# Reordering the opening of a hybrid recurrence and attention block: loads, transposes and affine steps

## The chip, the core and the metric

The kernel runs on one core of one Trainium2 chip. The metric is the device time of one execution in microseconds (us). TensorE is called PE here, VectorE DVE, ScalarE ACT, GpSimd POOL and SyncE SP, as in the profile.

## The reference, cut to what matters

One layer works on `x` (1024 tokens by 1024 columns, float32), conditioned by one vector `c`. The opening is the part that the change touches:

```python
mod = jax.nn.silu(c) @ w_ada[l] + b_ada[l]
shift, scale, gate = jnp.split(mod, 3, axis=-1)
h = rms_norm(x, g_pre[l]) * (1.0 + scale[:, None, :]) + shift[:, None, :]
proj = h @ w_in[l]
hq, hf, hi, hg, dq, dk, dv, dg, ma, mb = jnp.split(proj, split_idx, axis=-1)
...
y = jax.nn.sigmoid(ma) * (o_a @ w_branch_a[l]) + jax.nn.sigmoid(mb) * (o_b @ w_branch_b[l])
x = x + gate[:, None, :] * rms_norm(y @ w_out[l], g_post[l])
```

`o_a` comes from a chunked gated recurrence over four heads, `o_b` from a differential attention of four heads.

## The kernel before

All operands stay float32 in value: each product of the projection is made of three passes, high part by high part, low by high and high by low, where a "high" is a rounded copy (fp32r) and a "low" what the rounding left. So every block of `h` needs a high (`block_high`, ACT), then a low (`block_low`, DVE), and every weight block a high and a low too. After the opening, the projection is computed by a seven-product scheme (M1 to M7) on halves of rows, columns and depth, woven by hand with the recurrence and the attention. The order of every engine is written out; semaphores join the engines.

The opening, up to the 64 "first products" of groups 0 and 1, runs like this. SP issues all the loads on one queue: four tiles of `x` (512 KB each), two weight blocks, four more tiles of `x`, two weight blocks, then `w_ada` in three pieces of eight row blocks (`ada`; pieces 0 and 1 of 256 KB a load, piece 2 of 512 KB), then four weight blocks for the second depth half. ACT squares the eight tiles with a running sum (`square`), DVE and ACT make the root of the mean (`norm`, `root`), and the tiles are multiplied by it (`scale_x`; tiles 0 to 3 on DVE, 4 to 7 on ACT). PE transposes 16 blocks of 128 columns by 512 tokens into PSUM (`x_block`), and ACT copies each out (`x_out`). DVE sums `silu(c)` times `w_ada` piece by piece (`add_ada`, eight additions a piece, each waiting for the one before); PE turns each piece's sum into columns (`mod_columns`), and DVE makes scale and shift of them (`mod_piece`, counted by `s_mod`). ACT then applies scale and shift to each of the 16 blocks in place (`affine`), then the high; DVE makes the low, counted by `s_bl`. A first product of block `kk` waits for its low. POOL makes high and low of the eight weight blocks of groups 0 and 1 (lines 610 and 618): four for the first depth half as soon as they are loaded, four for the second when their ring slots come free with `s_proj`. DVE at last forms the sums of the seven-product scheme (M5, M6, M4, M7; lines 1536 to 1546); the low of M6 (line 1551) opens the stage behind.

Each of the four engines takes its instructions strictly in the written order, so an instruction that waits holds all behind it on its engine.

Of the kernel before, what the change touches and what calls it, by code (L numbers as in the profile page):

```python
# [13 lines left out]
P = 128  # L14
# [88 lines left out]

SLOTS = 2 * STEPS
# [96 lines left out]
def build(nc, x, c, w_ada, b_ada, g_pre, g_post, w_in, lb_logits, hg_norm_gain, lambda_q1, lambda_k1,  # L201
          lambda_q2, lambda_k2, diff_norm_gain, w_branch_a, w_branch_b, w_out, out):
    ctx = ExitStack()
    with ctx:  # L204
# [251 lines left out]
        def _(sp_):  # L456
# [27 lines left out]
            for half in range(2):  # L484
                for t in range(4 * half, 4 * half + 4):
                    sp_.dma_start(x_in[:, t * D:(t + 1) * D], x_v[t * P:(t + 1) * P, :]).then_inc(s_xl[t], 16)
                load_half(half, 0)
            for p, (a, b) in enumerate(PIECES):
                for kk in range(KT):
                    if p == 2 and kk == 0:  # L490
                        sp_.wait_ge(s_acc, KT)
                    sp_.dma_start(ada[p][kk][:, :].rearrange("p (z f) -> p z f", z=2),
                                  w_mod[kk * P:(kk + 1) * P, :, a * P:b * P]).then_inc(s_ada[p % 2][kk // 2], 16)
# [240 lines left out]
        def _(pe):  # L734
# [97 lines left out]
            def x_block(n):  # L832

                half, kk = divmod(n, KT)
                if n == 0:
                    pe.wait_ge(s_xna, 4)
                elif n == KT:
                    pe.wait_ge(s_xnb, 4)
                if n == 7:
                    pe.wait_ge(s_xt, 1)  # L840
                elif n >= 8:
                    pe.wait_ge(s_xt, n - 3 if n < 11 else n - 2)
# [34 lines left out]
            pe.wait_ge(s_xt, KT)  # L877
            for _ in range(2):
                pe.matmul(first_banks[3][0], ident[:, :], sc[:, 0:HALF], start=True, stop=True)
            for kk in range(4):  # L880
                pe.wait_ge(s_bl, kk + 1)
                for j in range(4):
                    if kk == 0:
                        pe.wait_ge(s_wlo, j + 1)
                    first_product(j, 0, 0, kk)
                if kk == 0:
                    mod_columns(1)
                elif kk < 3:
                    for n in range(4):
                        x_block(KT + 4 * (kk - 1) + n)  # L890
            mod_columns(2)
            pe.wait_ge(s_xt, 2 * KT)
            for j in range(4):
                if j == 3:
                    pe.wait_ge(s_mod, len(PIECES))
                for kk in range(4):
                    if j == 0:
                        pe.wait_ge(s_bl, 4 + kk + 1)
                    last = first_product(j, 0, 1, kk)
                last.then_inc(s_proj, 1)  # L900
# [96 lines left out]
        def _(act):  # L997
# [19 lines left out]
            def scale_x(t):  # L1017

                x_t = x_in[:, t * D:(t + 1) * D]
                act.activation(x_t, x_t, ACT.Copy, scale=r_x[:, t:t + 1]).then_inc(s_xnb, 1)  # L1020
# [9 lines left out]
            def affine(e):  # L1030

                kh, th, kk = e // 8, e // 4 % 2, e % 4
                t = part(xq[kh][th], kk)
                act.wait_ge(s_xt, KT * th + 4 * kh + kk + 1)
                act.activation(t, t, ACT.Identity, scale=mod_s[:, 4 * kh + kk:4 * kh + kk + 1],
                               bias=mod_b[:, 4 * kh + kk:4 * kh + kk + 1]).then_inc(s_b, 1)

            def block_high(e):

                kh, th, kk = e // 8, e // 4 % 2, e % 4  # L1040
                act.wait_ge(s_b, e + 1)
                act.activation(part(b_hi[HI_OF[kh][th]], kk), part(xq[kh][th], kk), ACT.Copy).then_inc(s_bh, 1)

            def blocks(e0, e1):

                affine(e0)
                for e in range(e0 + 1, e1):
                    affine(e)
                    block_high(e - 1)
                block_high(e1 - 1)  # L1050
# [11 lines left out]
            for t in range(4, NT):  # L1062
                square(t)
            root(1)
            act.wait_ge(s_rsq, 2)
            for n in range(4):
                x_out(n)
            scale_x(4)
            x_out(4)
            x_out(5)  # L1070
            scale_x(5)
            x_out(6)
            x_out(7)
            act.wait_ge(s_mod, 1)
            blocks(0, 2)
            scale_x(6)
            scale_x(7)
            act.wait_ge(s_mod, 2)
            blocks(2, 4)
            for n in range(KT, KT + 4):  # L1080
                x_out(n)
            blocks(4, 5)
            for n in range(KT + 4, 2 * KT):
                x_out(n)
            blocks(5, 8)
            act.wait_ge(s_mod, 3)
            blocks(8, 16)
# [352 lines left out]
        def _(dve):  # L1440
# [14 lines left out]
            dve.tensor_scalar(gain_a, gain_a, RS_HALF, None, ALU.mult)  # L1455
            dve.tensor_scalar(gain_b, gain_b, (1.0 - LAM_INIT) * RS_HALF, None, ALU.mult).then_inc(s_gain, 1)
# [8 lines left out]
            def scale_x(t):  # L1465

                x_t = x_in[:, t * D:(t + 1) * D]
                dve.tensor_scalar(x_t, x_t, r_x[:, t:t + 1], None, ALU.mult).then_inc(s_xna, 1)
# [32 lines left out]

            norm(0)
            dve.wait_ge(s_rsq, 1)
            for t in range(4):
                scale_x(t)
            norm(1)
            for kk in range(KT):
                add_ada(0, kk)
# [3 lines left out]
            add_ada(1, 2)  # L1512
            add_ada(1, 3)
            block_low(0)
            add_ada(1, 4)
            add_ada(1, 5)
            block_low(1)
            add_ada(1, 6)
            add_ada(1, 7)
            add_ada(2, 0)  # L1520
            mod_piece(1)
            add_ada(2, 1)
            block_low(2)
            add_ada(2, 2)
            block_low(3)
            add_ada(2, 3)
            add_ada(2, 4)
            add_ada(2, 5)
            block_low(4)
            add_ada(2, 6)  # L1530
            add_ada(2, 7)
            mod_piece(2)
            for e in range(5, 8):
                block_low(e)
            for kk in range(4):
                dve.tensor_tensor(part(b_raw[M5], kk), part(xq[0][1], kk), part(xq[0][0], kk), ALU.subtract).then_inc(s_t1, 1)
                block_low(8 + kk)
            dve.wait_ge(s_t1, 4)
            for kk in range(4):
                block_low(12 + kk)  # L1540
            for kk in range(4):
                dve.tensor_tensor(part(b_raw[M6], kk), part(xq[1][1], kk), part(b_raw[M5], kk), ALU.subtract).then_inc(s_t2, 1)
# [387 lines left out]
```

## Time and profile before

| | |
|---|---|
| median of 3 runs | 894.53 us (893.11 to 895.3) |
| the profiled execution | 894.0 us, span 892.0 us |
| start of the first of the 64 first products | 31.48 us |
| start of the last pass of the 48th (the last of tile j = 1) | 71.42 us |
| start of the low of M6 (DVE, line 1551) | 75.06 us |

Times inside the span are counted from its start. The profiled execution's own time is 2.0 us above its span, and 0.5 us below the median.

### The profile page before, as it was taken

How to read it: one execution, taken by the hardware profiler on the slowest of the kernel's cores; microseconds unless marked ns; L12 is line 12 of the kernel's file. 1: busy time of each engine (PE TensorE's matmuls, PEld its weight loads, DVE VectorE, ACT ScalarE, POOL GpSimd, SP SyncE). 2: the span in 40 equal slices, each digit the busy share in tenths (PEclk: the TensorE clock that was granted, in tenths of full speed). 3: DMA queues.
4: the chain of work that ended last, by engine and by line, in shares of the span. 5: the costliest groups of instructions: out<-in, count | busy, mean ns of one | idle time of the engine just before them, and what ended most of it. 6: DMA issues, size and time to landing. Idle time of an engine off the chain costs nothing. (4 is left out here: it accounts for less than half of the span.)

```text
span 892.0 us, 13085 instructions
## 1 busy us (share of the span) xinstructions
PE 843.3 (95%) x4781; PEld 663.6 (74%) x4781; DVE 603.9 (68%) x707; ACT 471.5 (53%) x861; POOL 487.5 (55%) x366
## 2 busy tenths in 40 slices
PE   2899889999999999999999999999999999997997
PEld 2688667777777777776777777778788888885885
DVE  3889984788694988785887957846311355756775
ACT  7686323886344865435955337755554631323443
POOL 6054675355454545554545554566787722239884
PEclk9899899999999999999999999999999999999999
DMA  9914221102110110120120121021212562202222
GB/s 330 336 45 146 68 75 48 49 1 72 48 47 26 48 50 22 48 72 1 48 72 9 41 71 48 1 72 49 71 47 71 190 201 69 73 12 94 95 95 95
DMA packets 75586, 68.11 MB, mean 76 GB/s; under 512 B 3652, under 2 KB 65156, under 8 KB 75524
## 3 DMA queue, kind: packets, MB, share of 16 engines
q1 hardware_dynamic: 75408, 67.25, 23.4%
q8 instruction: 39, 0.64, 0.3%
q14 instruction: 23, 0.19, 0.1%
q10 hardware_dynamic: 116, 0.03, 0.0%
HBM read 58.88 MB, written 8.39 MB: 75 GB/s over the span
## 5 line engine op out<-in xcount | busy, mean ns | idle before, releaser
L618 POOL TENSOR_TENSOR w_lo<-w_raw,w_hi 128x512 fp32r<-128x512 f32 x140 | 193.5, 1383 | 257.6 <-ACT w_hi L1201 256.2
L939 PE MATMUL pj<-b_hi,w_hi 128*128 128x512 f32 x728 | 306.8, 421 | 10.5 <-issue 5.4
L941 PE MATMUL pj<-b_hi,w_lo 128*128 128x512 f32 x728 | 286.3, 393 | 0.0
L940 PE MATMUL pj<-b_lo,w_hi 128*128 128x512 f32 x728 | 285.9, 393 | 0.0
L939 PEld LDWEIGHTS pj<-b_hi,w_hi 128*128 128x128 f32 x728 | 137.7, 189 | 54.7 <-issue 17.1
L941 PEld LDWEIGHTS pj<-b_hi,w_lo 128*128 128x128 f32 x728 | 137.6, 189 | 30.7
L940 PEld LDWEIGHTS pj<-b_lo,w_hi 128*128 128x128 f32 x728 | 138.2, 190 | 26.4 <-issue 3.1
L1201 ACT ACTIVATE w_hi<-w_raw 128x512 fp32r<-128x512 f32 x132 | 82.8, 627 | 63.6 <-PE pj L941 57.5
L599 POOL TENSOR_TENSOR w_raw<-w_raw,w_raw 128x512 f32<-128x512 f32 x66 | 90.8, 1376 | 3.4 <-DMA w_raw<-in_w_in 0.5
L679 POOL TENSOR_TENSOR wb_lo<-wb_raw,wb_hi 128x512 fp32r<-128x512 f32 x16 | 23.2, 1450 | 62.8 <-ACT wb_hi L1271 62.8
L1216 ACT ACTIVATE p<-sp,cols 128x1024 f32<-128x1024 f32 (+7 forms) x64 | 46.8, 737 | 0.8
L696 POOL TENSOR_TENSOR w_lo<-y_all,w_hi 128x512 fp32r<-128x512 f32 x24 | 39.0, 1647 | 13.2 <-ACT w_hi L1367 12.8
L1227 ACT ACTIVATE at<-bx 128x512 f32<-128x512 f32 (+3 forms) x48 | 23.2, 484 | 41.7 <-PE bx L765 41.7
L1603 DVE TENSOR_TENSOR y_all<-pj,snap_a 128x512 f32<-128x512 f32 x8 | 5.5, 692 | 58.4 <-PE pj L941 58.4
L1634 DVE TENSOR_REDUCE cols<-sp 128x2 f32<-128x2048 f32 (+7 forms) x32 | 43.4, 1358 | 1.1
L771 PEld LDWEIGHTS by<-at,va_tok 128*128 128x128 f32 x288 | 36.3, 191 | 10.5 <-issue 8.8
L771 PE MATMUL by<-at,va_tok 128*128 128x128 f32 x288 | 38.0, 277 | 5.1 <-issue 2.9
L1633 DVE TENSOR_TENSOR sp<-sp,causal 128x256 f32<-128x256 f32 x32 | 13.8, 430 | 40.4 <-PE sp L756 40.4
L756 PE MATMUL sp<-dk,dq 64*128 64x512 f32 (+3 forms) x192 | 39.6, 517 | 0.4
L1622 DVE TENSOR_TENSOR q<-q,f 128x512 f32<-128x512 f32 x24 | 24.0, 1000 | 22.8 <-PE by L797 22.8
L1271 ACT ACTIVATE wb_hi<-wb_raw 128x512 fp32r<-128x512 f32 x16 | 10.1, 630 | 53.7 <-PE bx L978 27.2
L599 POOL TENSOR_TENSOR w_sum<-w_raw,w_raw 128x512 f32<-128x512 f32 x22 | 30.0, 1363 | 10.1 <-PE pj L941 8.0
(278 smaller groups left out, 1617.1 us busy)
## 6 DMA issues: line engine op xcount, KB each, us to landing
w_raw<-in_w_in SPq DMA_DIRECT2D x96, 256.0 KB, 4.1
x_in<-in_x SPq DMA_DIRECT2D x8, 512.0 KB, 7.0
ada<-in_w_ada SPq DMA_DIRECT2D x16, 256.0 KB, 7.1
ada<-in_w_ada SPq DMA_DIRECT2D x8, 512.0 KB, 7.6
ada_g<-in_w_ada SPq DMA_DIRECT2D x8, 512.0 KB, 3.7
res<-in_x SPq DMA_DIRECT2D x8, 512.0 KB, 3.9
out_x<-rows_o SPq DMA_DIRECT2D x7, 512.0 KB, 2.9
o_kepta<-oa SPq DMA_DIRECT2D x4, 512.0 KB, 5.8
```

Source lines behind the costliest of these rows:

```text
L599: pool.tensor_tensor(dst[:, :], a[:, :], b[:, :], op).then_inc(s_wsum, 1)
L618: pool.tensor_tensor(w_lo[slot(v)][:, :], raw[:, :], w_hi[slot(v)][:, :].bitcast(F32), ALU.subtract).then_inc(s_wlo, 1)
L696: pool.tensor_tensor(in_four(w_lo[slot(v)][:, :]), raw, in_four(w_hi[slot(v)][:, :].bitcast(F32)), ALU.subtract).then_inc(s_wlo, 1)
L756: last = pe.matmul(sp[:, m, c0:c1_], dq[rows, i * P:(i + 1) * P], dk[rows, c0:c1_], start=True, stop=True)
L771: last = pe.matmul(by[:, 0:P], va_tok[:, kk * P:(kk + 1) * P], at[:, kk * P:(kk + 1) * P], start=(kk == 0), stop=(kk == i))
L939: pe.matmul(bank[:, :], wh, part(b_hi[m], kk), start=(fresh and kk == 0), stop=False, skip_group_check=True)
L940: pe.matmul(bank[:, :], wh, part(b_lo[m], kk), start=False, stop=False, skip_group_check=True)
L941: last = pe.matmul(bank[:, :], wl, part(b_hi[m], kk), start=False, stop=(kk == 3), skip_group_check=True)
L1201: act.activation(w_hi[slot(v)][:, :], raw[:, :], ACT.Copy).then_inc(s_whj, 1)
L1216: act.activation(dst[:, 0:w], sp[:, m, 0:w], ACT.Exp, bias=nm[:, 2 * (i % 2) + m:2 * (i % 2) + m + 1], scale=0.125, accum_out=den[:, 2 * ( ...
L1622: dve.tensor_tensor(qv, qv, pairs[:, :, 0:1].to_broadcast(shape), ALU.mult)
L1634: dve.reduce_max(mx[:, 0:2], sp[:, :, 0:w], AX_X).then_inc(s_max, 1)
```

## The change

It changes the order of the opening and the engines of some of its steps; nothing is computed otherwise.

- SP: tiles 0 to 3 of `x`, piece 0 of `w_ada`, two weight blocks, two loads of piece 1, two weight blocks, the rest of piece 1, then tiles 4 to 7 of `x`, piece 2, and the other weights as before.
- PE: three matrix products on zeros and `mod_columns(0)` come first, then only four transposed blocks; the other twelve stand among the first products. The blocks use other PSUM banks (`XT_BANKS`).
- ACT: scales tiles 0 to 3 in place of tiles 4 to 7. For six blocks (0, 1 and 4 to 7) one instruction takes the block out of PSUM and applies scale and shift (`x_out_affine`). The squares of tiles 4 to 7 come later.
- DVE: scales tiles 4 to 7, applies scale and shift to the ten other blocks (`affine`), and its additions of piece 0 start ahead of `norm(0)`.

The core of the diff:

```diff
+DVE_AFFINE = [2, 3] + list(range(8, 16))
-        XT_BANKS = [0, 1, 2, 3, 4, 5, 6, 0, 4, 5, 6, 4, 5, 6, 4, 5]
+        XT_BANKS = [4, 5, 6, 3, 4, 5, 4, 5, 4, 5, 6, 6, 6, 6, 6, 6]
...
+            for t in range(4):
+                load_x(t)
+            for kk in range(KT):
+                load_ada(0, kk)
+            load_half(0, 0)
+            load_ada(1, 0)
+            load_ada(1, 1)
+            load_half(1, 0)
+            for kk in range(2, KT):
+                load_ada(1, kk)
+            for t in range(4, NT):
+                load_x(t)
+            sp_.wait_ge(s_acc, KT)
+            for kk in range(KT):
+                load_ada(2, kk)
...
-            for n in range(KT):
-                x_block(n)
             pe.wait_ge(s_const, N_CONST)
+            pe.wait_ge(s_acc, 2)
+            for _ in range(3):
+                pe.matmul(first_banks[0][0], ident[:, :], sc[:, 0:HALF], start=True, stop=True)
             pe.wait_ge(s_vec, 1)
             mod_columns(0)
+            for n in range(4):
+                x_block(n)
             for kk in range(4):
                 pe.wait_ge(s_bl, kk + 1)
                 for j in range(4):
                     if kk == 0:
                         pe.wait_ge(s_wlo, j + 1)
+                        if j == 2:
+                            x_block(4)
+                            x_block(5)
+                        if j == 3:
+                            pe.wait_ge(s_xt, 4)
                     first_product(j, 0, 0, kk)
                 if kk == 0:
                     mod_columns(1)
+                if kk == 2:
+                    x_block(6)
+                    x_block(7)
+            for n in range(KT, KT + 3):
+                x_block(n)
+            for kk in range(4):
+                pe.wait_ge(s_bl, 4 + kk + 1)
+                for j in range(2):
+                    if kk == 0:
+                        pe.wait_ge(s_xt, KT + j + 1)
+                    last = first_product(j, 0, 1, kk)
+                    if kk == 3:
+                        last.then_inc(s_proj, 1)
+                x_block(KT + 3 + kk)
+            x_block(2 * KT - 1)
             pe.wait_ge(s_xt, 2 * KT)
+            for j in (2, 3):
                 if j == 3:
                     pe.wait_ge(s_mod, len(PIECES))
                 for kk in range(4):
+                    if j == 2 and kk == 2:
+                        mod_columns(2)
                     last = first_product(j, 0, 1, kk)
                 last.then_inc(s_proj, 1)
...
+            def x_out_affine(e):
+                th, kk = divmod(e, 4)
+                n = KT * th + kk
+                act.wait_ge(s_xtr, n + 1)
+                act.wait_ge(s_mod, kk // 2 + 1)
+                act.activation(part(xq[0][th], kk), xt_bank[n], ACT.Identity, scale=mod_s[:, kk:kk + 1],
+                               bias=mod_b[:, kk:kk + 1]).then_inc(s_xt, 1)
...
+            for t in range(4):
+                scale_x(t)
+            for e in range(2):
+                x_out_affine(e)
+                block_high(e)
+            for n in range(2, 6):
+                x_out(n)
+            square(4)
+            square(5)
+            block_high(2)
+            block_high(3)
+            square(6)
+            square(7)
             root(1)
             x_out(6)
             x_out(7)
+            for e in range(4, 8):
+                x_out_affine(e)
+                block_high(e)
             for n in range(KT + 4, 2 * KT):
                 x_out(n)
+            for e in range(8, 16):
+                block_high(e)
...
+            def affine(e):
+                kh, th, kk = e // 8, e // 4 % 2, e % 4
+                t = part(xq[kh][th], kk)
+                dve.wait_ge(s_xt, KT * th + 4 * kh + kk + 1)
+                dve.wait_ge(s_mod, 2 if kh == 0 else 3)
+                dve.tensor_scalar(t, t, mod_s[:, 4 * kh + kk:4 * kh + kk + 1], mod_b[:, 4 * kh + kk:4 * kh + kk + 1],
+                                  ALU.mult, ALU.add).then_inc(s_b, 1)
...
+            for kk in range(3):
+                add_ada(0, kk)
             norm(0)
+            for kk in range(3, KT):
                 add_ada(0, kk)
             add_ada(1, 0)
             add_ada(1, 1)
             mod_piece(0)
             add_ada(1, 2)
+            block_low(0)
             add_ada(1, 3)
             block_low(1)
+            for kk in range(4, KT):
+                add_ada(1, kk)
+            dve.tensor_scalar(gain_a, gain_a, RS_HALF, None, ALU.mult)
+            dve.tensor_scalar(gain_b, gain_b, (1.0 - LAM_INIT) * RS_HALF, None, ALU.mult).then_inc(s_gain, 1)
+            mod_piece(1)
+            affine(2)
+            affine(3)
+            block_low(2)
+            block_low(3)
             add_ada(2, 0)
+            norm(1)
+            dve.wait_ge(s_rsq, 2)
+            for t in range(4, NT):
+                scale_x(t)
             add_ada(2, 1)
             add_ada(2, 2)
+            for e in range(4, 8):
+                block_low(e)
+                add_ada(2, e - 1)
             add_ada(2, 7)
+            for kk in range(4):
+                sum_5(kk)
             mod_piece(2)
+            for e in range(8, 12):
+                affine(e)
             for kk in range(4):
                 block_low(8 + kk)
+                affine(12 + kk)
             for kk in range(4):
                 block_low(12 + kk)
+                sum_6(kk)
```

## Rows read from the trace of the kernel before

**Rows 1.** The profile page, busy us, share and instructions of each engine over the whole span.

```profile
PE 843.3 (95%) x4781; PEld 663.6 (74%) x4781; DVE 603.9 (68%) x707; ACT 471.5 (53%) x861; POOL 487.5 (55%) x366
```

**Rows 2.** Busy time by stretch (us), granted PE clock, DMA share, GB/s.

```profile
0.00:8.00 8.00, 0.00 (x0) 0.00 (x0) 0.00 (x0) 4.28 (x6) 6.68 (x28) 1.00 0.76 274
...
16.00:24.00 8.00, 6.25 (x32) 6.01 (x32) 5.62 (x9) 7.00 (x13) 3.71 (x4) 1.00 1.11 344
...
28.00:32.00 4.00, 4.00 (x8) 1.73 (x8) 3.02 (x6) 3.33 (x5) 0.00 (x0) 0.52 1.06 379
...
90.00:120.00 30.00, 26.17 (x182) 20.82 (x181) 28.23 (x31) 8.13 (x14) 19.62 (x11) 0.89 0.29 88
```

**Rows 3.** The timeline of the opening (start us, us, engine, line).

```profile
13.55 2.74 DVE L1468 TENSOR_SCALAR x_in<-x_in,cols 128x1024 f32<-128x1024 f32 x4 [1.13 <-ACT cols L1015]
...
20.56 5.69 DVE L1480 SCALAR_TENSOR_TENSOR acc<-ada,cols,acc 128x512 f32<-128x512 f32 x7
...
26.39 1.84 PE L857 MATMUL sp<-ones,acc 128*128 128x1 f32 x8 [3.79 <-DVE acc L1480]
...
31.48 0.66 PE L868 MATMUL by<-b_hi,w_hi 128*128 128x512 f32 x1
...
36.27 0.16 DVE L1489 SCALAR_TENSOR_TENSOR cols<-cols 128x2 f32<-128x2 f32 x1
...
50.37 1.89 DVE L1499 TENSOR_TENSOR b_lo<-xq,b_hi 128x512 fp32r<-128x512 f32 x3
```

**Rows 4.** Instructions by line and form, first 76 us (count, busy us, mean ns).

```profile
L1480 DVE SCALAR_TENSOR_TENSOR acc<-ada,cols,acc 128x1024 f32<-128x1024 f32 x7 | 9.0, 1281 | 0.2
...
L1008 ACT ACTIVATE sq_x<-x_in 128x1024 f32<-128x1024 f32 x8 | 8.4, 1053 | 0.5
...
L1020 ACT ACTIVATE x_in<-x_in,cols 128x1024 f32<-128x1024 f32 x4 | 4.5, 1159 | 0.0
...
L1026 ACT ACTIVATE xq<-pj 128x512 f32<-128x512 f32 x5 | 3.0, 606 | 1.1 <-PE pj L844 1.1
...
L1035 ACT ACTIVATE xq<-xq,cols 128x512 f32<-128x512 f32 x16 | 12.6, 811 | 7.2 <-DVE cols L1489 7.2
...
L1042 ACT ACTIVATE b_hi<-xq 128x512 fp32r<-128x512 f32 x16 | 9.5, 622 | 0.0
```

**Rows 5.** The timeline, POOL beside DVE in the opening.

```profile
9.50 0.61 POOL L610 CAST w_hi<-w_raw 128x512 fp32r<-128x512 f32 x1 [1.92 <-DMA w_raw<-in_w_in]
...
18.97 1.27 POOL L618 TENSOR_TENSOR w_lo<-w_raw,w_hi 128x512 fp32r<-128x512 f32 x1
...
19.04 1.48 DVE L1477 TENSOR_SCALAR acc<-ada,cols 128x512 f32<-128x512 f32 x1
...
26.17 0.48 DVE L1477 TENSOR_SCALAR acc<-ada,cols 128x512 f32<-128x512 f32 x1
```

**Rows 6.** The timeline, POOL beside DVE at the second weight half.

```profile
53.52 4.03 POOL L610 CAST w_hi<-w_raw 128x512 fp32r<-128x512 f32 x1 [33.28 <-PE bx L870]
...
60.88 1.78 DVE L1499 TENSOR_TENSOR b_lo<-xq,b_hi 128x512 fp32r<-128x512 f32 x1
...
62.06 1.07 POOL L610 CAST w_hi<-w_raw 128x512 fp32r<-128x512 f32 x1
...
62.59 5.52 DVE L1542 TENSOR_TENSOR b_raw<-xq,b_raw 128x512 f32<-128x512 f32 x4
...
65.93 1.62 POOL L618 TENSOR_TENSOR w_lo<-w_raw,w_hi 128x512 fp32r<-128x512 f32 x1
```

**Rows 7.** The timeline at the end of the opening.

```profile
68.70 0.39 PE L870 MATMUL bx<-b_hi,w_lo 128*128 128x512 f32 x1
...
71.36 2.28 DVE L1546 TENSOR_TENSOR b_raw<-xq,xq 128x2048 f32<-128x2048 f32 x1
...
71.42 0.39 PE L870 MATMUL pj<-b_hi,w_lo 128*128 128x512 f32 x1
...
75.06 2.29 DVE L1551 TENSOR_TENSOR b_lo<-b_raw,b_hi 128x2048 fp32r<-128x2048 f32 x1 [1.42 <-ACT b_hi L1098]
```

More of the change, by code:

```diff
@@ L483, in _, with load_x, load_ada @@
             w_mod = w_ada[0, :, 0:2 * D].rearrange("k (z f) -> k z f", z=2)
[L484 to L493, printed above, removed]
+            def load_x(t):
+                sp_.dma_start(x_in[:, t * D:(t + 1) * D], x_v[t * P:(t + 1) * P, :]).then_inc(s_xl[t], 16)
+            def load_ada(p, kk):
+                a, b = PIECES[p]
+                sp_.dma_start(ada[p][kk][:, :].rearrange("p (z f) -> p z f", z=2),
+                              w_mod[kk * P:(kk + 1) * P, :, a * P:b * P]).then_inc(s_ada[p % 2][kk // 2], 16)
+            for t in range(4):
[13 more added lines that the diff above has]
+                load_ada(2, kk)
             for half in range(2):
@@ L838, in x_block @@
                     pe.wait_ge(s_xnb, 4)
[L839 to L842, printed above, removed]
+                taken = [e for e in range(n) if XT_BANKS[e] == XT_BANKS[n]]
+                if taken:
+                    pe.wait_ge(s_xt, taken[-1] + 1)
                 for t in range(4):
@@ L1028, in _ @@
             HI_OF = ((M1, M7), (M2, M3))
[L1030 to L1036, printed above, removed]
+            def x_out_affine(e):
[5 more added lines that the diff above has]
+                               bias=mod_b[:, kk:kk + 1]).then_inc(s_xt, 1)
             def block_high(e):
                 kh, th, kk = e // 8, e // 4 % 2, e % 4
-                act.wait_ge(s_b, e + 1)
+                if e in DVE_AFFINE:
+                    act.wait_ge(s_b, DVE_AFFINE.index(e) + 1)
+                else:
+                    act.wait_ge(s_xt, KT * th + kk + 1)
                 act.activation(part(b_hi[HI_OF[kh][th]], kk), part(xq[kh][th], kk), ACT.Copy).then_inc(s_bh, 1)
[L1044 to L1050, printed above, removed]
             square(0)
@@ L1061, in _ @@
             root(0)
[L1062 to L1071 removed]
+            act.wait_ge(s_rsq, 1)
+            for t in range(4):
[11 more added lines that the diff above has]
+            square(7)
+            root(1)
             x_out(6)
             x_out(7)
[L1074 to L1082, printed above, removed]
+            for e in range(4, 8):
+                x_out_affine(e)
+                block_high(e)
             for n in range(KT + 4, 2 * KT):
                 x_out(n)
[L1085 to L1087 removed]
+            for e in range(8, 16):
+                block_high(e)
             def first_out(j, th):
@@ L1500, in block_low, with sum_5, sum_6 @@
                                   ALU.subtract).then_inc(s_bl, 1)
-            norm(0)
[L1503 to L1507, printed above, removed]
+            def affine(e):
[5 more added lines that the diff above has]
+                                  ALU.mult, ALU.add).then_inc(s_b, 1)
+            def sum_5(kk):
+                dve.tensor_tensor(part(b_raw[M5], kk), part(xq[0][1], kk), part(xq[0][0], kk), ALU.subtract).then_inc(s_t1, 1)
+            def sum_6(kk):
+                dve.wait_ge(s_t1, kk + 1)
+                dve.wait_ge(s_b, DVE_AFFINE.index(12 + kk) + 1)
+                dve.tensor_tensor(part(b_raw[M6], kk), part(xq[1][1], kk), part(b_raw[M5], kk), ALU.subtract).then_inc(s_t2, 1)
+            for kk in range(3):
+                add_ada(0, kk)
+            norm(0)
+            for kk in range(3, KT):
                 add_ada(0, kk)
```

35 lines of the change are left out of this document (2 added, 33 removed).

## The prediction

> **What bounds the kernel now.** The page first: PE is busy 95% of the span [rows 1], so PE work that can start earlier, with everything behind it following, shortens the kernel, and the opening is where PE waits. The stretches show it: PE does nothing in the first 8 us, then runs at half clock (0.52) between 28 and 32 us [rows 2]. The timeline says what it waits for: the first product starts at 31.48, 3.7 us after the first columns were made (26.39, after 3.79 us without work) [rows 3]. From there to the end of the 48th product at 71.42 + 0.39 = 71.8 PE has hardly a gap; four products take 71.42 - 68.70 = 2.72 us, 0.68 each [rows 7].
>
> The second thing to see is DVE. It carries 24 additions, 16 lows and the sums of the opening; its last sum ends at 73.64, and the low of M6 then waits 1.42 us for ACT's high and starts at 75.06 [rows 7]. Behind that, between 90 and 120 us, DVE is busy 28.23 of 30 us, more than PE (26.17) [rows 2]. So a shift of the opening's end, either way, is passed on whole: the stage behind has no slack on DVE. The question is how early PE's 48th product, and the low of M6 behind it, can come.
>
> The third is POOL beside DVE. An addition's first product of 128x512 takes 0.48 us alone (26.17) but 1.48 at 19.04, where a POOL low ran from 18.97 to 20.24: DVE stood until POOL had finished [rows 5]. At 62.59 four sums take 5.52 us with POOL's casts and lows of two weight blocks between them [rows 6]; lows without POOL come 0.63 apart (1.89 for three) [rows 3], so four such would be 2.5 and two weight blocks cost DVE 3.0 us: 1.5 each. One row says otherwise: the cast at 53.52 lasted 4.03 us, standing behind DVE's lows and sums, and cost DVE nothing [rows 6]. Before, the first four weight blocks met DVE mostly idle; the other four met it busy.
>
> **The change part by part.** *Loads.* Bytes and issues are the same; their order differs. By 8 us 2.19 MB are in (274 GB/s), after that some 0.349 MB a us (the stretch gives 344 to 379) [rows 2]; the first weight block, at 2.36 MB, should be in at 8.5 and was used at 9.50 [rows 5], so I add 1.0. Then the first two loads of piece 0 (2.62 MB: 0.43 MB or 1.2 us after 8.0, and 1.0) are usable at 10.3, all of piece 0 (4.19) at 14.8, weight blocks at 15.5, 16.3, 18.5 and 19.3, piece 1 between 17.8 and 23.8, tiles 4 to 7 of x at 25 to 29. Piece 2 queues behind them on SP with its wait for piece 0's sums, which are done before SP comes to it: nothing.
>
> *Additions of piece 0.* 0.48 + 7 x 0.81 (7 in 5.69 [rows 3]), plus 0.4 for the norm now between them: 10.3 to 16.9, against 26.25 before. ACT's scaling of tiles 0 to 3, 4 x 1.16 [rows 4] from 13.5, ends at 18.2, where DVE took 2.74 [rows 3]; the additions cover it, since the blocks are needed only when the columns are. The three products on zeros stand behind a wait for two additions and end before the columns are due: nothing.
>
> *To the second modulation piece.* From 16.1, when the first weight block has landed, DVE has to do before the second low: addition 0.81, two of piece 1 1.3, mod_piece 0.35, two more additions 1.6, two lows 1.26: 5.3 us. POOL has four weight blocks in the same stretch, 4 x 1.5 = 6.0. Together the second low ends at 27.4 (without POOL at 23.7: there DVE waits for loads and for ACT's highs). Four additions (3.2), PE's columns (1.84 at half clock [rows 3], so 0.92) and mod_piece: 32.1, against 36.27 + 0.16 = 36.43 before [rows 3]. The first product starts at 24.3, 7 us earlier, but the columns of piece 1 stand in front of block 1 on PE, so the lead is 4.3 us here.
>
> *To the scaled second half.* A chain of DVE and ACT: affine on DVE 0.45, two highs 1.14, two squares with their sums 2.5 [rows 4], norm 0.4, root 0.25, four tiles on DVE 2.74, hand-offs 0.4: 7.9, to 40.0. PE meanwhile makes blocks 1 to 3 and two transposed blocks (9.1 us, to 40.7). The affine of 128x512 on DVE isn't in the trace; between 0.34 (half of a 1024 column scaling, 2.74 / 4 / 2 [rows 3]) and 0.81 (an addition); 0.45, near the 0.48 of the other single-input product [rows 5]. For ten that is -1 to +4 us of DVE. The combined copy and affine of ACT lies between 0.61 and 0.81 [rows 4]; 0.8. ACT is rid of ten affines of 0.81, but ACT ends no wait from here on, so that gains nothing.
>
> *To the third piece.* Two additions of 1024 (1.3 each [rows 4]) to 42.6, as ACT's first high is ready; four lows and four additions 7.7, the last addition 1.3, four sums 2.5: 54.3. Now the fifth and sixth weight blocks come, freed as PE ends j = 0 and 1: 3.0; mod_piece: 57.7. PE's new waits for its banks (each transposed block after ACT has emptied the bank for it: some 1.1 us a return trip, two of them after the eighth low at 49.2) bring j = 2 to 52.8 and the third columns to 57.3, no later than this mod_piece, so they cost nothing while DVE is so late, and are the bound when it isn't (first rival).
>
> *To the end.* Eight affines 3.6, eight lows 5.0, three sums 1.9, and POOL's last two weight blocks with the first sum of the next group (3.0 + 1.2): the 16th low ends at 72.4; before it ended at 62.66 [rows 6], and PE had 4 us in hand over it. Now PE waits for it: 0.68 + 2.72 more, 75.8 against 71.8. DVE's last sum ends near 77.7, inside the high that ACT makes after PE. **Sum: +4.0 us** against the execution's own 894.0 (span 892.0 and 2.0 outside), which is 0.5 below the median. I predict 898.2.
>
> The row against which this hangs is the cast at 53.52. The Trainium skill (GPSIMD Engine Reference, Key points) says that POOL shares its memory interfaces with DVE and contends with DVE instructions that read two tensors from SBUF or run in a two-port mode, which names the additions, the lows and the affines that this change lays beside POOL's weights. By that rule the sum is +4.0; by the cast's row alone it would be the first rival's. The rows at 19.04 and 62.59 agree with the page, the cast's doesn't show the loss.
>
> **Rivals.** *POOL gives way.* If DVE runs on and POOL waits, as at 53.52, the second low ends at 23.7, mod_piece 1 at 28.4, the scaling at 36.3, mod_piece 2 at 52.8 (now behind PE's columns), the 16th low at 63.3 and the 48th product at 67.8: -4.0 us, 890. For it: that one row, and tight runs of DVE work. Against: each addition waits for the one before, which leaves POOL a gap, and the rows of four sums alternate even without such waits. It decides at half the price, about 0.75 us of DVE for a weight block.
>
> *Half of it hidden.* POOL's blocks fall into DVE's waits for loads, squares and columns: around 0.75 a block, 894.5 within 2. For it: the second half of the chain has some 2 us of such waits. The early start then buys what the ten affines and the moved scaling cost: the change does not do what its order says.
>
> *The clock falls.* PE is without work from about 27.9 to 30.7, between block 0 and the second columns; before, 3.79 us without work ended at a granted clock of 0.52, which lasted to the first products [rows 2, 3]. If it falls, blocks 1 to 3 run at the lower of the two levels (1.2 in place of 2.4 GHz) for some 5 us and lose 2.6, on top of the sum: 901. The gap is shorter than the one that the trace shows, so this is the smaller chance.
>
> **How the numbers follow.** About 0.3%, 2.7 us, is what a measurement of this kernel can tell from no change. The sum as it stands: 0.46; its bounds (affines, and POOL at 1.1 to 1.9 a block) are +1 to +6, so 0.33 slower and 0.13 same. With the clock: 0.10, all slower. POOL gives way: 0.24, 0.22 of it faster. Half hidden: 0.20, of which 0.12 same, 0.05 slower, 0.03 faster. Faster 0.25, same 0.27, slower 0.48. The range reaches from the first rival, 890.5, to the clock's, 901; the likeliest case alone is 895.5 to 900.5.
>
> **What would show it.** Right: additions of piece 1 stretched to 1.3 us and more beside POOL between 16 and 27 us; the second modulation piece near 32; the 16th low after 70; the 48th product ending near 76. Wrong: DVE's additions at 0.75 with POOL busy, the 16th low before 65. A granted clock of 0.5 behind 30 us would speak for the third rival. The forecast is wrong as a whole if the stage behind 75 us does not pass the shift on.

## The result, and the profile after

The changed kernel takes 899.09 us (median of 20 runs) where the kernel before, on the same chip, takes 895.59 (20 runs): a ratio of 1.0038, 95% interval 1.0027 to 1.0050, so 3.5 us slower. The profiled execution has a span of 897.6 us against 892.0.

The engines line of the page answers to [rows 1]:

```profile
PE 845.7 (94%) x4783; PEld 662.2 (74%) x4783; DVE 613.7 (68%) x717; ACT 463.1 (52%) x845; POOL 483.6 (54%) x366
```

PE does the same work in a longer span; DVE carries 9.8 us more although only ten instructions were added to it. The stretches (busy us of PE, PEld, DVE, ACT, POOL with their counts, granted clock, DMA share, GB/s) say where; four answer to [rows 2], those at 56 and 64 are new:

```profile
0.00:8.00 8.00, 0.00 (x0) 0.00 (x0) 0.00 (x0) 4.29 (x6) 6.70 (x28) 1.00 0.74 273
16.00:24.00 8.00, 4.03 (x26) 2.62 (x24) 6.46 (x8) 4.11 (x6) 7.67 (x8) 0.98 1.12 338
28.00:32.00 4.00, 3.83 (x21) 2.98 (x20) 2.78 (x8) 3.17 (x7) 0.00 (x0) 1.00 1.04 389
56.00:64.00 8.00, 5.72 (x23) 3.78 (x21) 7.89 (x10) 3.08 (x6) 5.65 (x5) 1.00 0.54 154
64.00:68.00 4.00, 3.41 (x8) 2.70 (x9) 4.00 (x8) 3.13 (x4) 0.00 (x0) 0.58 0.73 212
90.00:120.00 30.00, 23.87 (x175) 18.54 (x175) 29.60 (x27) 9.32 (x14) 20.21 (x13) 0.93 0.17 53
```

The loads come as fast as before. Between 16 and 24 POOL and DVE are now busy together (POOL 7.67 of 8 us, before 3.71 [rows 2]), and between 56 and 64 PE, which had no gap there, works 5.72 of 8 us and then at a granted clock of 0.58. The timeline of the opening, against [rows 3, 5]:

```profile
10.54 0.49 DVE L1501 TENSOR_SCALAR acc<-ada,cols 128x512 f32<-128x512 f32 x1 [1.21 <-DMA ada<-in_w_ada]
...
18.95 1.33 POOL L635 TENSOR_TENSOR w_lo<-w_raw,w_hi 128x512 fp32r<-128x512 f32 x1
...
19.18 1.64 DVE L1504 SCALAR_TENSOR_TENSOR acc<-ada,cols,acc 128x512 f32<-128x512 f32 x1
...
21.61 1.57 DVE L1504 SCALAR_TENSOR_TENSOR acc<-ada,cols,acc 128x512 f32<-128x512 f32 x1 [0.30 <-DMA ada<-in_w_ada]
...
24.13 1.76 DVE L1504 SCALAR_TENSOR_TENSOR acc<-ada,cols,acc 128x512 f32<-128x512 f32 x1
...
24.26 0.79 PE L884 MATMUL by<-b_hi,w_hi 128*128 128x512 f32 x1 [4.10 <-DVE b_lo L1523]
...
30.93 0.16 DVE L1513 SCALAR_TENSOR_TENSOR cols<-cols 128x2 f32<-128x2 f32 x1
...
31.20 1.00 DVE L1532 TENSOR_SCALAR xq<-xq,cols 128x512 f32<-128x512 f32 x2
```

The first product is 7.2 us earlier (24.26 against 31.48) and the second modulation piece 5.3 us (31.09 against 36.43): the change does what its order says. But three additions that take 0.75 us alone (as the narrow kernels below show) take 1.57 to 1.76 while a POOL subtraction runs. Then the end of the opening, against [rows 6, 7]:

```profile
50.77 5.05 DVE L1537 TENSOR_TENSOR b_raw<-xq,xq 128x512 f32<-128x512 f32 x4
...
53.07 1.60 POOL L635 TENSOR_TENSOR w_lo<-w_raw,w_hi 128x512 fp32r<-128x512 f32 x1
...
56.19 3.28 DVE L1532 TENSOR_SCALAR xq<-xq,cols 128x512 f32<-128x512 f32 x4
...
60.75 1.76 DVE L1523 TENSOR_TENSOR b_lo<-xq,b_hi 128x512 fp32r<-128x512 f32 x1
...
62.44 1.50 DVE L1532 TENSOR_SCALAR xq<-xq,cols 128x512 f32<-128x512 f32 x1
...
62.56 0.50 PE L884 MATMUL by<-b_hi,w_hi 128*128 128x512 f32 x1 [1.40 <-DVE b_lo L1523]
...
64.59 0.78 PE L884 MATMUL by<-b_hi,w_hi 128*128 128x512 f32 x1 [1.06 <-DVE b_lo L1523]
...
69.59 0.68 DVE L1523 TENSOR_TENSOR b_lo<-xq,b_hi 128x512 fp32r<-128x512 f32 x1
...
75.62 0.39 PE L886 MATMUL pj<-b_hi,w_lo 128*128 128x512 f32 x1
...
76.05 0.60 ACT L1120 ACTIVATE q<-pj 128x512 f32<-128x512 f32 x1
...
78.58 2.29 DVE L1596 TENSOR_TENSOR b_lo<-b_raw,b_hi 128x2048 fp32r<-128x2048 f32 x1 [3.19 <-ACT b_hi L1124]
```

The lead is gone by 56 us (third piece at 56.08, before at 50.45): the four sums take 5.05 us, and the affine steps of the second depth half follow on DVE, four in 3.28 and one in 1.50. The 16th low ends at 70.27 (before 62.66). For the 48th product two more rows of the kernel before are needed:

```profile
72.10 0.39 PE L870 MATMUL pj<-b_hi,w_lo 128*128 128x512 f32 x1
...
72.53 0.60 ACT L1094 ACTIVATE q<-pj 128x512 f32<-128x512 f32 x1
```

Its last pass there is this row at 72.10, and not the one at 71.42 in the table of the kernel before: `pj` gets four products from 69.61 on, 0.68 us apart, and the fourth ends at 72.49; ACT's copy of the tile follows at once. So the 48th product ends at 76.01 instead of 72.49, ACT's copy starts at 76.05 instead of 72.53, and the low of M6 at 78.58 instead of 75.06: each **3.52 us later, which is what the medians differ by.** The profiled executions differ by 5.6; the other 2.2 us come in a later stretch, of which more below.

### The profile page after: what moved, and what is told of

Same layout as the page of the kernel before. It is cut to its first block and busy times, and to the rows that moved or that the text cites. A ratio compares the mean times of both kernels' runs of the same rounds, so it can differ in the third digit from the quotient of the medians.

```text
span 897.6 us, 13102 instructions
## 1 busy us (share of the span) xinstructions
PE 845.7 (94%) x4783; PEld 662.2 (74%) x4783; DVE 613.7 (68%) x717; ACT 463.1 (52%) x845; POOL 483.6 (54%) x366
## 2 busy tenths in 40 slices
DMA packets 75586, 68.11 MB, mean 76 GB/s; under 512 B 3652, under 2 KB 65156, under 8 KB 75524
## 5 line engine op out<-in xcount | busy, mean ns | idle before, releaser
L1227 ACT ACTIVATE w_hi<-w_raw 128x512 fp32r<-128x512 f32 x132 | 82.8, 627 | 63.3 <-PE pj L973 57.6
```

What stands on the lines that cost most here:

```text
L1227: act.activation(w_hi[slot(v)][:, :], raw[:, :], ACT.Copy).then_inc(s_whj, 1)
```

## The experiments

Two theories. **POOL's turn:** POOL's casts and subtractions of the eight weight blocks now meet DVE's chain and stretch it. **DVE's own load:** the ten affine steps given to DVE are what it lacks time for, and POOL's part is small. Besides these, the waits and the low clock of PE at 60 to 68 us had to be weighed. Marks of all profiles (us, each of one execution; ratio of the timed runs to those of the kernel before on the same chip, with its 95% interval; "stretch" is from the low of M6 to the reduction some 56 us later, line by line the same work):

| kernel | second piece | 16th low ends | low of M6 | stretch | span | median | ratio |
|---|---|---|---|---|---|---|---|
| before | 36.43 | 62.66 | 75.06 | 56.26 | 892.0 | 895.59 | 1 |
| changed | 31.09 | 70.27 | 78.58 | 58.44 | 897.6 | 899.09 | 1.0038 [1.0027, 1.0050] |
| first 4 blocks narrow | 28.46 | 67.58 | 76.55 | 56.13 | 893.4 | 897.04 | 1.0022 [1.0004, 1.004] |
| last 4 narrow | 30.74 | 66.09 | 73.20 | 58.48 | 892.2 | 895.23 | 1.0 [0.9979, 1.002] |
| affine steps on ACT | 31.00 | 68.26 | 75.26 | 56.24 | 892.1 | 894.59 | 1.0003 [0.998, 1.0026] |
| both tiles by block | 30.68 | 69.88 | 77.05 | 58.44 | 896.0 | 898.06 | 1.0034 [1.0014, 1.0055] |
| all 8 narrow | 28.53 | 63.86 | 71.00 | 58.28 | 890.3 | 892.73 | 0.9963 [0.9938, 0.9988] |
| before, all 8 narrow | 35.82 | 60.61 | 76.11 | 58.42 | 895.4 | 894.62 | 0.999 [0.9969, 1.0012] |
| ACT and both tiles | 32.01 | 69.32 | 76.33 | 56.16 | 893.0 | 894.45 | 0.9981 [0.9962, 1.0001] |
| the same, two banks | 30.60 | 68.24 | 75.72 | 56.70 | 893.1 | 895.40 | 0.9996 [0.9977, 1.0015] |
| casts on ACT | 30.71 | 69.09 | 77.78 | 56.16 | 894.5 | 898.07 | 1.0025 [1.0008, 1.0042] |
| casts and 4 affine steps on ACT | 32.68 | 70.38 | 76.68 | 56.26 | 893.5 | 895.05 | 1.0006 [0.9985, 1.0026] |

### POOL's weight blocks made narrow

Each block's cast and subtraction cover 8 of 512 columns, the rest being left out; every instruction and wait stays. Where the first four are narrow, POOL besides sets their buffers to zero at the start (eight instructions and a wait, not printed below).

```
-                split(v, 0, w_raw[j // 2][2 * (j % 2) + kh])
+                if v < 4:            # v >= 4 in the second, v < 8 in the two with all
+                    ...              # cast and subtraction of raw[:, 0:8] alone
+                else:
+                    split(v, 0, w_raw[j // 2][2 * (j % 2) + kh])
```

> The changed kernel, but POOL makes high and low of the first four weight blocks only in their first 8 of 512 columns (the rest is zero). Theory (POOL's instructions take DVE's time): the second low ends near 24 in place of 26.5, the second modulation piece is ready near 28.6 in place of 31.1, the low of M6 starts near 76 in place of 78.6; about 2.5 us faster than the changed kernel, 896.5. Rival (DVE's own list is what got longer, POOL's blocks fall into its waits): the second piece stays at 31, no change, 899.

> The changed kernel, but POOL makes high and low of weight blocks five to eight only in their first 8 columns. Theory: the four sums of M5 take 2.5 us in place of 5.05, the 16th low ends near 66 in place of 70.3, the 48th product near 72 in place of 76.0, the low of M6 starts near 75; 3.5 us faster, 895.5. Rival (own list): the 16th low comes at most 1 us earlier, 898 to 899.

With the first four narrow, two rows of the timeline stand against 21.61 and 24.13 above; with the last four narrow, one against 50.77:

```profile
21.24 0.75 DVE L1516 SCALAR_TENSOR_TENSOR acc<-ada,cols,acc 128x512 f32<-128x512 f32 x1 [1.76 <-DMA ada<-in_w_ada]
...
22.51 0.75 DVE L1516 SCALAR_TENSOR_TENSOR acc<-ada,cols,acc 128x512 f32<-128x512 f32 x1
```

```profile
50.03 2.50 DVE L1544 TENSOR_TENSOR b_raw<-xq,xq 128x512 f32<-128x512 f32 x4
```

The additions are back at 0.75 and the sums at 2.50, half of 5.05. The first four blocks cost 2.63 us at the second piece, less than their collisions add up to, because DVE otherwise waits 1.76 us for a load there. The last four cost 4.18 us at the 16th low. Little of that comes from the four sums, 2.55 us shorter though they are: the third piece gains 0.47 us (55.61 against 56.08), since PE's columns for it end only at 55.59 in the changed kernel, and with short sums DVE waits for them; 3.7 us come from the lows and affine steps behind it. Without the last four the total is that of the kernel before; without the first four it stays above (1.0022). Next, all eight together, and the same in the kernel before as a control.

> The changed kernel with all eight weight blocks that GpSimd splits in the opening cut to 8 of their 512 columns (so the first two output tiles are computed from those columns alone). If the collisions with GpSimd are the whole loss, this is the two narrow runs together: second modulation part 2.6 us earlier (28.4 to 28.5), the four sums of block group 5 in about 2.5 us instead of 5.05, 16th low near 63.4 (as in the kernel before), low part of M6 at 71 to 72 and a total of 892 to 893, below the kernel before. If instead DVE's two shared-out groups of affine steps are the loss by themselves and GpSimd only adds noise, the low of M6 stays above 75 and the total at 896 or more.

> The control: the kernel before with the same eight weight blocks cut to 8 columns (the same columns left out). If GpSimd costs the changed kernel more because the change moved DVE's work into its path, the kernel before gains little: its TensorE was about 4 us behind the 16th low, so the low of M6 comes at most 1 to 2 us earlier than 75.06 and the total lies at 893 to 895. If GpSimd's collisions cost both kernels alike, the low of M6 comes 3 us or more earlier and the total falls to 891 to 892, and then the narrow runs do not explain the difference of the two kernels.

From the timeline of the changed kernel with all eight narrow:

```profile
53.23 0.16 DVE L1525 SCALAR_TENSOR_TENSOR cols<-cols 128x4 f32<-128x4 f32 x1
...
59.22 6.41 POOL L621 TENSOR_TENSOR w_raw<-w_raw,w_raw 128x512 f32<-128x512 f32 x1
...
63.18 0.68 DVE L1535 TENSOR_TENSOR b_lo<-xq,b_hi 128x512 fp32r<-128x512 f32 x1
...
71.00 2.29 DVE L1608 TENSOR_TENSOR b_lo<-b_raw,b_hi 128x2048 fp32r<-128x2048 f32 x1 [1.03 <-ACT b_hi L1136]
```

And of the kernel before with all eight narrow, the same marks and, in a second fence, a stretch of its opening; the third fence is that stretch of the kernel before as it is:

```profile
59.32 1.29 DVE L1511 TENSOR_TENSOR b_lo<-xq,b_hi 128x512 fp32r<-128x512 f32 x2 [0.53 <-ACT b_hi L1054]
...
76.11 2.29 DVE L1563 TENSOR_TENSOR b_lo<-b_raw,b_hi 128x2048 fp32r<-128x2048 f32 x1 [8.54 <-ACT b_hi L1110]
```

```profile
52.00:56.00 4.00, 4.00 (x14) 3.14 (x13) 4.00 (x8) 4.00 (x7) 1.79 (x1) 0.67 0.00 0
```

```profile
52.00:56.00 4.00, 4.00 (x19) 3.30 (x18) 4.00 (x8) 4.00 (x8) 2.48 (x1) 1.00 0.00 0
```

This pair decides. Rid of POOL, the changed order brings the low of M6 7.6 us earlier and the total below the kernel before. The kernel before gains nothing that can be told (0.999): its 16th low comes 2 us earlier and DVE then stands 8.54 us before the low of M6, because PE set the end there. (Its low of M6 is even 1 us later; the granted clock fell in that execution at 52 to 56 us, which is PE's time too.) So the price is POOL's, and it counts only in the new order, which made DVE the engine that PE waits for. One row shows the opposite: POOL's sum for the next group, which was not made narrow, lasted 6.41 us from 59.22 while DVE's lows beside it kept 0.68. There POOL gave way; in the changed kernel the same sum took 1.73 us (61.92) and the affine step beside it 1.50. So of what the narrow blocks gain, about 1 us (1.50 against 0.53) is this sum's, by an estimate from these rows.

### The affine steps, and the order of the products

The first edit gives the affine steps of blocks 8 to 15 back to ACT; the second takes the products of both tiles block by block in the second depth half, to fill PE's waits.

```
-            for e in range(8, 12):
-                affine(e)                    # on DVE
...
-                affine(12 + kk)
+            affine(8)                        # on ACT
+            for e in range(9, 16):
+                affine(e)
+                block_high(e - 1)
```

```
-            for j, th in ((0, 0), (1, 0), (0, 1), (1, 1)):
+            for th in range(2):
...
+                    pe.wait_ge(s_bl, 8 + 4 * th + kk + 1)
+                    for j in range(2):
```

> The changed kernel with the affine steps of the eight blocks of the second depth half given back to ACT; all else as changed, nothing left out. Theory (POOL and DVE share their time): DVE is rid of 3.4 us and waits for ACT between its lows, where POOL's blocks fit: lows 1.22 us apart from 57.6, the 16th ends near 66.5, the 48th product near 71.5, the low of M6 starts near 74.5; 4 us faster, 895, about the kernel before. Rival (the clock, PE's waits between lows): the lows come no earlier than PE needs them, the clock falls again near 64, gain under 1.5 us, 897.5 or more.

> The changed kernel, but in the second depth half PE takes block by block the products of tiles j = 0 and 1 together, in place of all four blocks of j = 0 and then of j = 1; nothing is left out. Rival (PE's waits between lows and the fall of its clock near 64.7 make the loss): PE has two products for each low, the granted clock stays at 1.0, the 48th product ends near 72.8 in place of 76.0. The low of M6 then waits for DVE's last sum, which stays at 75.4: starts near 75.5, 3 us faster, 896. Theory (POOL and DVE alone): DVE's times up to its last sum do not move, the clock fall costs nothing that counts, at most 1 us faster.

With the affine steps on ACT the low of M6 starts at 75.26 and the total is that of the kernel before, POOL's collisions all in place (the sums still take 5.05 us). So both theories name a term that is large enough alone: POOL's turns (7.6 us at the low of M6) or the eight affine steps (3.3). They are one stretch of DVE's time. What ends the opening then is not the same: with the blocks narrow it is PE (48th product to 68.42, ACT's copy of it at 68.46); with the affine steps on ACT it is ACT, which works without a pause from the third piece to that copy at 72.76, where PE was done at 72.18.

The timeline and a stretch of the kernel with both tiles taken by block:

```profile
62.17 0.50 PE L884 MATMUL by<-b_hi,w_hi 128*128 128x512 f32 x1 [0.80 <-DVE b_lo L1525]
```

```profile
64.00:68.00 4.00, 3.80 (x17) 3.14 (x18) 4.00 (x9) 3.12 (x5) 0.00 (x0) 1.00 0.64 186
```

PE's waits for the lows 9 to 11 shrink from 0.41 + 1.40 + 1.06 to 0.31 + 0.80 + 0.37 us, the granted clock stays at 1.00, and the 48th product ends at 72.67, as the rival had it (72.8): 3.3 us earlier, with DVE's lows only 0.4 us earlier. So nearly the whole delay of that product arises on PE, in its waits for those lows and at its low clock; DVE's lateness works through them. The low of M6 gains only 1.5 us of it, because the two tiles now end together: ACT starts on the first at 72.03 and has four steps of it ahead of its copy of the second at 74.54. The profiled span is 1.6 us shorter than the changed kernel's; the ratio, 1.0034, can't tell that from nothing.

> The affine steps of blocks 8 to 15 back on ScalarE and, in the second half of the depth, the products of both tiles taken block by block, nothing left out. With the affine steps alone moved back the low of M6 came at 75.26 and the total was that of the kernel before; with the interleaving alone the low came 1.5 us earlier than in the changed kernel. If the two add up: low of M6 near 73.5 to 74, total 892.5 to 893.5 (faster than before by 0.1 to 0.25%), unless the stage behind it keeps the 2.2 us that it took in two of the runs (then 895). If the waits of TensorE in that stretch were only a consequence of late lows: low of M6 at 75.3 and total 894.6, no change.

> The version with the affine steps on ScalarE and both tiles together, and besides two PSUM banks in turn for the transposes of blocks 10 to 15 (in place of one), the second modulation part ahead of the four sums of block group 5 on DVE, and those sums among the next four lows. Theory (the order of the work on DVE in front of the lows sets the end of the opening): second modulation part about 5 us earlier (51), first low behind it earlier by as much, low of M6 near 71.5, total 891 to 892, below both kernels. Rival (the products of TensorE, back to back, set the end by then): low of M6 at 73 to 73.5 as in the version without it, total 892.5 to 893.5. Second rival: the stage behind the opening takes back 2 us, total 894 to 895.

The second of these adds to the first a second PSUM bank for the transposes of blocks 11, 13 and 15, the third modulation piece ahead of the four sums, and those among the next lows. Neither came where it was expected: the low of M6 at 76.33 and 75.72, not 73.5 and 71.5. In the first ACT again works without a pause from the third piece on, so that PE's earlier end (71.87 in place of 72.18) buys nothing: ACT's copy of q starts at 73.82 where it starts at 72.76 with the affine steps moved alone. These 1.06 us are there from the second piece on (32.01 against 31.00): in this execution the granted clock was 0.50 at 28 to 30 us (0.82 in the other), and DVE waited 2.04 us for the columns (0.99 in the other). In the second ACT waits 2.21 us for the first tile, which by block ends just before the second, and then has its four steps ahead of the copy, at 73.21. With two banks the third piece ends at 54.11 (forecast 51). Both are faster than the changed kernel, neither can be told from the kernel before.

### Which of POOL's instructions costs

The eight casts go to ACT, in its idle 3.8 us before its first affine step and among its later work; POOL keeps the subtractions. The second kernel also moves four affine steps.

```
-                split(v, 0, w_raw[j // 2][2 * (j % 2) + kh])
+                low(v, 0, w_raw[j // 2][2 * (j % 2) + kh])
...
+            for v in range(4):
+                weight_high(v)               # on ACT
```

> The changed kernel with the eight casts of weight blocks in the opening (GpSimd's line 627) on ScalarE, in front of its first shared affine step, behind its last transposed copy, and among its high parts of blocks 10 to 12; GpSimd keeps the eight subtractions. Nothing is left out. With all eight blocks narrow the low part of M6 came 7.6 us earlier than in the changed kernel (71.0 against 78.58). If each GpSimd instruction takes its turn from DVE, cast or subtraction, the casts are about half of it: second modulation part 1 to 1.3 us earlier (near 30), low of M6 near 75, total 895 to 896, level with the kernel before. If only the subtractions of two tiles collide: second modulation part at 30.8 to 31.1, low of M6 at 78 or more, total 898 to 899. If the casts make ScalarE late for its own steps: first low later than 24.5 and no gain.

> The version with the casts on ScalarE, and besides four of the eight late affine steps (blocks 12 to 15) on ScalarE, four staying on DVE; nothing is left out. Theory (DVE's time in front of the sixteenth low, made of its own affine steps and of what GpSimd takes from it, is the loss): low of M6 at 72 to 73, total 892 to 893, faster than both kernels by 0.3% against the one before. Rival (ScalarE, which now does casts, affine steps and high parts in turn, becomes the late one): low of M6 at 75 to 76, total 895 to 896, level with the kernel before.

Of the kernel with the casts on ACT, POOL and DVE rows of the timeline, one fence:

```profile
23.76 1.76 DVE L1518 SCALAR_TENSOR_TENSOR acc<-ada,cols,acc 128x512 f32<-128x512 f32 x1
...
58.66 3.19 POOL L635 TENSOR_TENSOR w_lo<-w_raw,w_hi 128x512 fp32r<-128x512 f32 x2 [3.67 <-ACT w_hi L1086]
...
59.22 1.51 DVE L1546 TENSOR_SCALAR xq<-xq,cols 128x512 f32<-128x512 f32 x1
...
60.65 1.75 DVE L1537 TENSOR_TENSOR b_lo<-xq,b_hi 128x512 fp32r<-128x512 f32 x1
```

The second piece gains 0.38 us, not 1 to 1.3, and the low of M6 0.8, not 3.6: beside the subtractions the addition still takes 1.76 us, the low 1.75 and the affine step 1.51. So "each POOL instruction takes its turn", with the casts as half of the price, is wrong: as long as the eight subtractions stay on POOL, nearly the whole price stays. Whether a cast costs little, or its place is taken by a subtraction that now follows at once, these rows don't tell apart. The version with four affine steps on ACT as well is level with the kernel before, as its rival expectation had it; in its profiled execution the second piece came 2 us later than in the one with the casts alone, so its later marks can't be set beside those (its granted clock, too, was 0.50 at 28 to 30 us, in the other 1.00). No version here that does the whole work is beyond doubt faster than both kernels; the nearest is the affine steps on ACT with both tiles by block.

### The longer stretch

> The changed kernel once more, unaltered, for one question: the stretch from the low part of M6 to the reduction near 131 us took 56.2 us in five of the profiled executions and 58.4 in five others, and the profile of the changed kernel had the longer one. If the length belongs to the kernel, it is 58.4 again and the span 897 to 898. If it differs from one execution to the next, it can be 56.2, with a span near 895.4; the opening up to the low of M6 is the same to 0.1 us in either case.

> The kernel before once more, unaltered, for the same question: its profile had the shorter stretch, 56.2 us. If the length belongs to the kernel, it is 56.2 again and the span 892. If it differs from one execution to the next, it can be 58.4, with a span near 894.2; low part of M6 at 75.0 to 75.1 in either case.

Repeated, the changed kernel took 58.81 us from the low of M6 to the reduction (span 899.3) and the kernel before 56.26 (span 892.0): each as in its first profile (of the changed kernel's other 1.4 us, 0.3 lie in front of the low of M6, where 0.1 was expected, and 1.0 behind the reduction). The shift of 3.5 us is unchanged to some 107 us after the start. Then, in the kernel before and in the changed kernel:

```profile
109.18 1.33 DVE L1622 TENSOR_TENSOR q<-q,f 128x512 f32<-128x512 f32 x1 [0.35 <-PE by L797]
...
114.23 0.50 PE L939 MATMUL pj<-b_hi,w_hi 128*128 128x512 f32 x1 [0.80 <-DVE dq L1603]
```

```profile
112.89 1.78 DVE L1667 TENSOR_TENSOR q<-q,f 128x512 f32<-128x512 f32 x1
...
114.59 1.77 DVE L1668 TENSOR_TENSOR k<-k,f 128x512 f32<-128x512 f32 x1
...
118.57 0.50 PE L971 MATMUL pj<-b_hi,w_hi 128*128 128x512 f32 x1 [2.96 <-DVE dq L1648]
```

PE waits 2.96 us for the sum dq instead of 0.80, after DVE updates of q and k that ran beside POOL. In the kernel before they ran beside POOL too (q 1.33, k 1.78), so what makes the longer form is not shown. The longer form also appeared in the kernel before with narrow blocks and in the one with the last four narrow, so it doesn't hang on the size or the sign of the shift. In the spans of the timed runs both kernels spread by 3.7 us and more (changed 895.8 to 899.5), so a profile can't say how often each form occurs; that stays open. The medians are 3.5 us apart, as much as the shift of the opening; that the longer form weighs on both kernels alike is not shown.

## Why the prediction was right

The forecast was +4.0 us, 898.2; measured 3.5 and 899.09, inside the range and with the forecast's sign. The mechanism held (DVE beside POOL takes back the early start, and PE has to wait for the lows), but the sum came out so near by luck: misses of opposite sign cancel. Point by point:

- **Loads and first product: right.** First addition at 10.54 (forecast 10.3), first product at 24.26 (24.3).
- **The chain without POOL: right.** The forecast's own figures for it, given under the first rival, are second low 23.7, second piece 28.4, scaling done 36.3, third piece 52.8, 16th low 63.3, 48th product 67.8. With all eight blocks narrow: 23.93, 28.53, 36.21, 53.39, 63.86, 68.42. Its 67.8 is not worked out there (63.3 + 0.68 + 2.72 would be 66.7). The affine step, estimated at 0.45 us, measured 0.50 to 0.53.
- **POOL's price: right in kind, too large.** The forecast put it at 1.5 us of DVE a block and 9.1 us at the 16th low (72.4 against 63.3). It measured 6.4 (70.27 against 63.86). Up to the third piece it was 2.7 where 4.9 were reckoned: 2.6 for the first four blocks (3.7 at the second low in the forecast, of which DVE's wait for a load hides a part), and at most 0.5 for the two blocks in the four sums, which cost DVE 1.28 us each, but at a place where PE's columns are not ready much earlier. Behind it 3.7 where 4.2 were reckoned. So the second piece came at 31.09 (32.1) and the third at 56.08 (57.7).
- **What ends the opening: the step that failed.** "Now PE waits for it", the 16th low, "0.68 + 2.72 more": PE used the 16th low only at 72.44, 2.2 us after it was made. It was late already, through its waits for the lows 9 to 11 (0.41 + 1.40 + 1.06 us), behind which the clock fell: the eight passes from 64.59 to 68.11 took 3.52 us where nine later ones took 2.07, so 1.7 us more. Two misses of opposite sign, 2.1 us less at the low and some more on PE, left the 48th product at 76.01 (forecast 75.8); that they cancel is luck.
- **The base of the sum: misread.** The forecast sets its 75.8 against 71.8, but the 48th product of the kernel before ended at 72.49 (row 72.10 above). From that base its own sum is +3.3, and 76.01 is the measured +3.5. (Its 898.2 lies between the 898.0 that +4.0 gives on the execution's 894.0 and the 898.5 on the median.) Two readings beside it are off without bearing on the sum: the first product stood 3.25 us behind the end of the columns (26.39 + 1.84 = 28.23), not 3.7, and the 16th low was used at 68.93, 6.3 us after 62.66, so PE had more in hand than 4 us.
- **The third rival, the clock:** in the changed kernel its place was wrong. From 27.9 on PE still had products of block 0 to do, to 29.47, behind two transposed blocks and its own low clock (0.17 us of idle before the columns), and from 28 on the clock was 1.00. It was 0.50 at 24 to 27 us, after 4.10 us without work, and cost nothing, since the columns waited for DVE; and 0.58 at 64 to 68, where it cost those 1.7 us. In two of the versions the lower level lasted to 30 us, where the rival had it, and in one of these the second piece came 1.0 us later by it.
- **The first rival, POOL gives way:** what it would bring is what the kernel with narrow blocks shows, 0.9963. In the changed kernel DVE gave way beside most subtractions (POOL lost time too: at 49.84 a subtraction took 2.12 us, in the kernel before 1.26 at 10.20), so the cast that stood 4.03 us behind DVE [rows 6] was the wrong row to hope on. That row is no stray, as POOL's sum of 6.41 us in the narrow kernel shows; what decides which of the two gives way is not shown. That POOL contends with DVE instructions with two SBUF inputs or in a two-port mode is stated in the Trainium skill (GPSIMD Engine Reference, Key points); the sums at 5.05 against 2.50 agree, and the affine step, at 1.51 against 0.53 beside a subtraction, has one tensor input, so by that rule it would be of the second kind, which no row shows.
- **The stage behind passes the shift on: right** to 107 us and for the two medians; the 2.2 us that the profiled executions add were not foreseen. The versions follow it less closely: with the last four narrow the low of M6 is 1.9 us earlier than before at a ratio of 1.0, with ACT and both tiles 1.3 us later at 0.9981.

## What to carry to other kernels

An engine's work that is early and cheap while its neighbour is idle can become dear when the neighbour's chain is moved beside it: before moving loads or steps, lay the two engines' rows of the new stretch side by side and price the collisions, not the instructions. Where a gain at the front is bought by giving more steps to the engine that feeds the next gate, follow that engine to the gate: here 7.2 us won at the first product were all spent by 56 us. Take the last row of a tile from the engine that uses it next, not from the look of the rows: one product more or less was 0.7 us here. And a control on the kernel before (the same work taken out of it) tells whether a cost belongs to the change or was there all along.

## What the runs showed of the hardware

- Beside a POOL subtraction of 128x512 a DVE addition takes 1.57 to 1.76 us instead of 0.75, a low 1.76 instead of 0.68 and an affine step, with one tensor input, 1.51 instead of 0.53. The other way round, a POOL sum took 6.41 us beside back-to-back lows and sums of DVE that kept 0.68 each. Taking the casts away from POOL brought the second piece 0.38 us forward, taking nearly all of casts and subtractions 2.63.
- The granted clock fell from 1.00 to the lower level behind three waits of PE of 0.41, 1.40 and 1.06 us, none of them long; with waits of 0.31, 0.80 and 0.37 at the same place it stayed at 1.00. The waits alone don't tell it: in the kernel before with narrow blocks it fell to 0.67 at 52 to 56 us, where PE was busy throughout, and in the kernel before, with the same work there, it stayed at 1.00.
- A step of 2.2 us in a stretch of equal work, some 30 us behind the change, appears and disappears between kernels whose openings end up to 8 us apart. A profile taken alone would have shown the change as 5.6 us instead of 3.5.
